# The opening of a feed-forward: three weight sums, the diagonal of r and its spreading in another order

## The chip, the cores and the metric

The kernel runs on one core of a Trainium2 chip. The metric is the device time of one execution in microseconds (us), and the time of a kernel is the median of its runs. In one core, TensorE does the matrix products into PSUM, VectorE and ScalarE read PSUM and work on SBUF, GpSimd (POOL) and SyncE (SP) here issue the DMA transfers. The engines run their own lists of instructions, in order, and wait for each other through semaphores. There is no planner: the order of each list is written out by hand.

## The reference

One layer of an encoder on two sequences with the same weights: 16 meta tokens, 256 prompt tokens and 1024 sample tokens, 1296 columns in all, each a vector of 1024.

```python
h = h + 0.5 * swiglu(rmsnorm(h, ffn1_norm), ffn1_w_gate, ffn1_w_up, ffn1_w_down)   # 1024 -> 2816 -> 1024
h = h + token_mixing(rmsnorm(h, mix_norm), ...)                                     # recurrence and convolution
h = h + 0.5 * swiglu(rmsnorm(h, ffn2_norm), ffn2_w_gate, ffn2_w_up, ffn2_w_down)
y = rmsnorm(h, final_norm)[:, 16:]
# swiglu(x, g, u, d) = (silu(x @ g) * (x @ u)) @ d
# rmsnorm(x, w) = x * rsqrt(mean(x * x) + 1e-6) * w
```

Everything is float32.

## The kernel before, in words

The state H stands in SBUF as 8 rows of 128 channels by 1296 columns. Both feed-forwards are written by the same functions `ffn(i, lo, ...)`, one in each engine's list, with i = 0 (all 1296 columns) and i = 1 (the 16 meta columns left out, 1280). Each runs over NF = 22 slices m of 128 hidden channels. For a slice, the gate and the up product are computed together as a 2 by 2 block product in Strassen's manner (Winograd's form): the columns of H in two halves, the 1024 input channels in two halves, the gate and the up weights as A11, A12, A21 and A22. That takes seven products P1 to P7 in place of eight, with sums of weights S1 to S4 and sums of inputs T1 to T4 as operands. So that float32 accuracy is kept, each operand is split into a rounded high part (ScalarE casts it) and the low part that is left (VectorE subtracts it), and each product is made of high x high, high x low and low x high: 4 blocks x 3 parts x 2 column quarters = 24 matmuls, at L769.

The list `SEQ` (L70) gives the order of the products, and every engine's `ffn` walks over it with the counter q. For slices 0 and 1, whose work is mixed, it is: 0 (0,P2), 1 (0,P1), 2 (1,P2), 3 (1,P1), 4 (0,P6), 5 (1,P6), 6 (0,P5), 7 (1,P5), 8 (0,P7), 9 (1,P7), 10 (0,P3), 11 (0,P4), 12 (1,P3), 13 (1,P4). From 14 on each slice has its seven in turn. This stretch 0 to 13 is the opening: in it the inputs themselves are still to be made. What each engine does in it:

- VectorE (L1896 to L1974). At step q: `take_product` adds product q - 1 from PSUM into QT (for P1, ScalarE's `copy_s1` copies it and `take_product` of P2 follows), `lo_of(q + 2)` makes the low part of the weights two products ahead (L1779), and then comes what the step has of its own: low parts of inputs (`p1_low` to `p7_low`, L1703 and L1701, four instructions each), sums of inputs (`t1_sums` to `t4_sums`, L1706), and `weight_sums` (S1 to S4, L1676 to L1684, one 128x512 instruction each; `sum_made` counts them, and `SUM_AT` says which count belongs to which sum). For slice 1 the sums have no buffer of their own: S1 is written over A21, S4 over A12, and S2 and S3 into quarters of QT[1].
- ScalarE (L1247 to L1277). `x_parts` casts the high parts of the inputs (L1131, L1133) and makes scaled copies (L1146, L1155); `cast(q + 2)` (L1206) casts the weights; it may run three products ahead at most, the ring of AW has three places.
- TensorE (L751 to L777). Product q waits for its low part of weights, for the inputs if m = 0, and for the take of product q - 3, whose PSUM banks it uses.
- The norm. The factors r = 1 / rms of the columns are not put into the inputs: the products are scaled with them afterwards (`scale_gate`, `scale_up`). In the second feed-forward the squares of H are summed over the rows by VectorE (`add_square`, L1622) and over the channels by TensorE (`row_sums`, L708). VectorE makes the mean (`mean_squares`), ScalarE its root (`roots`, L1084 and L1085), VectorE the inverse and a matrix DIAG that has r on the diagonal of each block of 128 columns (`inverse_and_diagonals`, L1589). TensorE multiplies DIAG with ones (`spread_r`, L720), which puts r on all 128 partitions, in three pieces of 512, 512 and 256 columns (the last with the 16 meta columns if i = 0, L728). The pieces go to the small PSUM banks 1, 0, 1 (`R_BANKS`), so the third needs the bank of the first. VectorE copies each piece to R (`r_back`, L1608).
- SyncE (L446 to L461) loads the weights of slice m + 2 into the place of slice m when the last readers of it are through: for the gate weights of slice 2 these are the low parts of P1 and P2 and the sum S4 of slice 0; for its up weights the low part of (0,P4).

Of the kernel before, what the change touches and what calls it, by code (L numbers as in the profile page):

```python
# [14 lines left out]
META = 16  # L15
# [5 lines left out]
KD = D // P  # L21
DFF = 2816
NF = DFF // P
# [60 lines left out]
MADE = ("S1", "S2", "S3", "S4")  # L84
SUM_AT = {x: n for n, x in enumerate([(m, s) for m in range(NF) for s in (MADE if m != 1 else ("S3", "S1", "S2", "S4"))])}
AT_TILE = {"P1": range(0, 4), "P2": range(16, 20), "P6": (6, 7, 22, 23), "P5": range(8, 12), "P7": range(24, 28),
# [120 lines left out]
def encoder(nc, x_prompt, x_sample, meta_tokens, ffn1_norm, ffn1_w_gate, ffn1_w_up, ffn1_w_down, mix_norm,  # L207
# [3 lines left out]
    with ctx:  # L211
# [445 lines left out]
        def _(pe):  # L657
# [61 lines left out]

            def spread_r(n, lo):  # L720

                pe.wait_ge(diag_ready, n + 1)
                diag = T1 if n == 1 else DIAG
                for b, (c0, c1) in zip(R_BANKS, COL_PIECES):
                    bank = small_piece(b)
                    mm = nc.tensor.matmul(bank[:, 0:c1 - c0], ones[:], diag[:, META + c0:META + c1], start=True, stop=True)  # L726
                    if c1 == DATA and not lo:
                        mm = nc.tensor.matmul(bank[:, c1 - c0:c1 - c0 + META], ones[0:META, :], diag[0:META, 0:META],  # L728
                                              start=True, stop=True)
                    mm.then_inc(c_full[b], 1)  # L730
# [15 lines left out]
            def ffn(i, lo):  # L746
# [5 lines left out]
                for q_, (m, p) in enumerate(SEQ):  # L752
# [23 lines left out]
                    if (m, p) == (1, "P7"):  # L776
                        spread_r(norm, lo)  # L777

# [288 lines left out]
        def _(act):  # L1067
# [53 lines left out]

            def x_parts(i, lo, gain):

# [11 lines left out]
                def begin():  # L1135
                    if i:
                        act.wait_ge(t_full[1], OUT_T[1] + 4)
                    else:
                        act.wait_ge(t_free[0], 7)
                        act.wait_ge(t_free[1], 6)  # L1140
                    for kk in range(KH):
                        cast("P2", kk, H[:, kk + KH, lo:lo + hw], g(kk + KH))
                    for kk in range(KH):
                        cast("P1", kk, H[:, kk, lo:lo + hw], g(kk))
                    for kk in range(KH):
                        nc.scalar.activation(tile_f(T1_LOW[kk])[:, 0:hw], H[:, kk, lo:lo + hw], ACT.Copy,  # L1146
                                             scale=g(kk)).then_inc(x_scaled, 1)
                    if i:
                        squared(2, KD - 1, META)
# [34 lines left out]
            def ffn(i, lo, gain, after_half):  # L1184
# [61 lines left out]

                for q in range(2):  # L1247
                    cast(q)
                later = x_parts(i, lo, gain)
                for q, (m, p) in enumerate(SEQ):  # L1250
# [4 lines left out]
                    if q in later:  # L1255
                        later[q]()
                    if q == 7:
                        roots(2 * i, lo)
# [275 lines left out]
        def _(dve):  # L1534
# [66 lines left out]

            def r_back(n, lo):

                for b, (c0, c1) in zip(R_BANKS, COL_PIECES):
                    bank = small_piece(b)
                    if c1 == DATA and not lo:
                        nc.vector.tensor_copy(R[:, 0:META], bank[:, c1 - c0:c1 - c0 + META])
                    nc.vector.tensor_copy(R[:, META + c0:META + c1], bank[:, 0:c1 - c0]).then_inc(c_free[b], 1)  # L1608
# [78 lines left out]
            def ffn(i, lo, gain, start, after_half):  # L1687
# [93 lines left out]
                def take_product(m, p):  # L1781
# [4 lines left out]
                    if p == "P2":  # L1786
                        dve.wait_ge(s1_copied, i * NF + m + 1)
                        ins = tt(q0, bank, q2, ALU.add)  # L1788
                    if p == "P6":
                        ins = tt(q1, bank, q2, ALU.add)  # L1790
                    if p == "P5":
# [110 lines left out]
                for q, (m, p) in enumerate(SEQ):  # L1902
# [20 lines left out]
                    if q == 2:  # L1923
                        start(2)
                        weight_sums(i, 1, ("S3", "S1", "S2", "S4"))
                        t4_sums()
                    if q == 3:
                        p6_low()
                    if q == 4:
                        p5_low()  # L1930
                    if q == 5:
                        t3_sums()
                    if q == 6:
                        p7_low()
                    if q == 7:
                        p3_low()
                    if q == 8:
                        p4_low()
                    if q == 9:
                        inverse_and_diagonals(2 * i, lo)  # L1940
                    if q == 10:
                        r_back(2 * i, lo)
                    if q == 11:
# [95 lines left out]
            def tokens_start(step):  # L2039
# [3 lines left out]
                if step == 0:  # L2043
                    mean_squares(0, 0)
                if step == 1:
                    weight_sums(0, 0, MADE[2:4])

# [300 lines left out]
            for n in range(KD):  # L2348
# [3 lines left out]
                tt(H[:, n, META:T], SET[n % 2][:, 0:DATA], RESIDUAL[n], ALU.add).then_inc(t_free[n % 2], 1)  # L2352
                if n:
                    add_square(2, n - 1, META)

            def sums_start(step):
                if step == 0:
                    add_square(2, KD - 1, META)
                if step == 1:
                    dve.wait_ge(t_full[0], OUT_T[0] + 4)  # L2360
                    weight_sums(1, 0, MADE[0:2])
                    dve.wait_ge(t_full[1], OUT_T[1] + 4)
                    weight_sums(1, 0, MADE[2:4])
                if step == 2:
# [52 lines left out]
```

## Time and profile before

| | us |
|---|---|
| three runs | 2500.34, 2506.38, 2508.54 |
| median of them | 2506.38 |
| profiled execution, its own time | 2509.91 |
| its span, first to last instruction | 2507.9 |
| TensorE busy | 2395.4 |
| VectorE busy | 1783.7 |
| ScalarE busy | 804.4 |
| opening of the first feed-forward | about 27 to 104 |
| opening of the second feed-forward | about 1631 to 1711 |

The profile is of one execution. Its times count from the start of the span; the matmuls' ends are modelled. "PE" is TensorE's matmuls, "PEld" its weight loads, "DVE" VectorE, "ACT" ScalarE, "POOL" GpSimd, "SP" SyncE. A row of the list of instructions in order of time has start, duration (us), engine, line, operation, written tile <- read tiles, shape and count, where several alike that follow each other are merged; in brackets, if the engine was idle before it, for how long and what ended that. The granted clock is TensorE's, as a share of its full 2.4 GHz; 0.50 is 1.2 GHz.

### The profile page before, as it was taken

To read this page: it belongs to the slowest core of one execution; us is meant where nothing else is said; L and a number is where in the kernel's file an instruction comes from. 1 tells how busy PE (TensorE), PEld (TensorE's weight loads), DVE (VectorE), ACT (ScalarE), POOL (GpSimd) and SP (SyncE) were. 2 spreads that over 40 slices of the span, in tenths; PEclk is the share of its full clock that TensorE was granted. 3 is DMA by queue.
4 is the path that set the end of the run, shared out by engine and by line. 5 is a ranking of instruction groups with operands and counts; after the bars stand their busy time and mean duration, and the time that the engine had idled before them with its cause. 6 is when DMAs were issued, how large, how long until landed. Compare 5 with 4: busy or idle time off the path is not lost.

```text
span 2507.9 us, 36715 instructions
## 1 busy us (share of the span) xinstructions
PE 2395.4 (96%) x15203; PEld 2279.0 (91%) x15203; DVE 1783.7 (71%) x2199; ACT 804.4 (32%) x1090; POOL 348.0 (14%) x579
## 2 busy tenths in 40 slices
PE   6999999999999999999999789979999999999998
PEld 6899999999999988888888667769999999999998
DVE  6876767677575558979888875497767677765764
ACT  6422222223333423323232433252222222333342
POOL 2112121113111100000000000102222111221110
PEclk8999999999999999999999898989999999999999
DMA  6345464548766410110111211315464544586652
GB/s 222 120 138 167 137 160 100 119 92 239 277 223 219 156 62 26 45 36 28 33 38 36 98 42 58 123 31 163 139 169 140 135 108 108 138 290 210 227 180 103
DMA packets 244389, 322.14 MB, mean 128 GB/s; under 512 B 13569, under 2 KB 196801, under 8 KB 244225
## 3 DMA queue, kind: packets, MB, share of 16 engines
q0 software_dynamic: 54448, 189.18, 25.4%
q1 hardware_dynamic: 189776, 130.63, 17.1%
q8 instruction: 120, 1.97, 0.3%
q14 instruction: 45, 0.36, 0.0%
HBM read 222.19 MB, written 120.64 MB: 137 GB/s over the span
## 4 chain that ended last, share of the span: by engine, by line
PE 83%; DVE 10%; DMA 2%; issue 2%; ACT 2%; SPq 0%; POOL 0%; DVEq 0%; ACTq 0%; POOLq 0%
PE PS L769 41%; PE PS L805 18%; PE PS L675 18%; PE PS L853 2%; DMA WLF<-in_ffn_w_down 1%; DVE COUT L2199 1%; DMA AR<-in_ffn_w_up 1%; DVE WL L1543 1%; ACT XB L1133 1%; DVE XEF L1706 0%; PE PS L879 0%; PE PS L743 0%; PE PS L726 0%; DVE HR L1703 0%; PE PS L981 0%
## 5 line engine op out<-in xcount | busy, mean ns | idle before, releaser
L769 PE MATMUL PS<-XB,AW 128*128 128x324 f32 (+1 forms) x5280 | 960.8, 312 | 24.6 <-DVE QT L1788 9.7
L769 PEld LDWEIGHTS PS<-XB,AW 128*128 128x128 f32 x5280 | 828.1, 189 | 26.6 <-issue 21.1
L805 PE MATMUL PS<-XB,WH 128*128 128x324 f32 (+1 forms) x1792 | 342.3, 313 | 13.4 <-DVE UD L1873 5.0
L769 PE MATMUL PS<-HR,AW 128*128 128x324 f32 (+1 forms) x1408 | 322.8, 310 | 0.0
L805 PEld LDWEIGHTS PS<-XB,WH 128*128 128x128 f32 x1792 | 285.2, 190 | 17.0 <-DVE H L1871 5.7
L769 PEld LDWEIGHTS PS<-HR,AW 128*128 128x128 f32 x1408 | 237.6, 189 | 0.0
L675 PE MATMUL PS<-XH,WH 128*128 128x512 f32 (+2 forms) x864 | 229.8, 375 | 4.2 <-issue 2.5
L675 PE MATMUL PS<-XL,WH 128*128 128x512 f32 (+2 forms) x864 | 220.0, 363 | 0.0
L675 PE MATMUL PS<-XH,WL 128*128 128x512 f32 (+2 forms) x864 | 219.1, 362 | 0.0
L1206 ACT ACTIVATE AW<-AR 128x512 fp32r<-128x512 f32 x136 | 85.6, 632 | 387.4 <-PE PS L769 381.4
L805 PE MATMUL PS<-XB,WL 128*128 128x324 f32 (+1 forms) x896 | 206.1, 311 | 0.0
L1543 DVE TENSOR_TENSOR WL<-WR,WH 128x1024 fp32r<-128x1024 f32 (+2 forms) x129 | 140.2, 1089 | 92.1 <-ACT WH L1230 68.9
L1206 ACT ACTIVATE AW<-AS 128x512 fp32r<-128x512 f32 x168 | 105.6, 630 | 286.6 <-PE PS L769 274.6
L2199 DVE SCALAR_TENSOR_TENSOR COUT<-GLU,CWT,COUT 128x1311 f32<-128x1311 f32 x120 | 189.5, 1580 | 2.0
L675 PEld LDWEIGHTS PS<-XH,WH 128*128 128x128 f32 x864 | 146.2, 193 | 29.0 <-issue 7.3
L675 PEld LDWEIGHTS PS<-XL,WH 128*128 128x128 f32 x864 | 146.7, 192 | 26.3
L1779 DVE TENSOR_TENSOR AW<-AS,AW 128x512 fp32r<-128x512 f32 x168 | 115.0, 684 | 77.9 <-ACT AW L1206 77.8
L675 PEld LDWEIGHTS PS<-XH,WL 128*128 128x128 f32 x864 | 146.0, 191 | 26.1
L769 PE MATMUL PS<-XE,AW 128*128 128x324 f32 (+1 forms) x704 | 161.8, 311 | 0.0
L1230 ACT ACTIVATE WH<-WR 128x1024 fp32r<-128x1024 f32 (+3 forms) x90 | 83.5, 932 | 225.2 <-DVE WR L1853 132.1
L805 PEld LDWEIGHTS PS<-XB,WL 128*128 128x128 f32 x896 | 151.7, 190 | 0.0
L1841 DVE TENSOR_TENSOR XB<-XBF,XB 128x648 fp32r<-128x648 f32 (+1 forms) x112 | 88.2, 825 | 60.1 <-ACT XB L1238 60.1
(298 smaller groups left out, 3269.5 us busy)
## 6 DMA issues: line engine op xcount, KB each, us to landing
operand_P<-QT POOLq DMA_DIRECT2D x110, 324.0 KB, 3.4
operand_P<-QT POOLq DMA_DIRECT2D x110, 320.0 KB, 3.4
AR<-in_ffn_w_gate SPq DMA_DIRECT2D x44, 512.0 KB, 3.9
AR<-in_ffn_w_up SPq DMA_DIRECT2D x44, 512.0 KB, 8.3
down_sum_E<-in_ffn_w_down POOLq DMA_DIRECT2D x88, 256.0 KB, 7.4
XBF<-operand_P POOLq DMA_DIRECT2D x56, 324.0 KB, 5.5
XBF<-operand_P POOLq DMA_DIRECT2D x56, 320.0 KB, 5.3
WR<-in_ffn_w_down SPq DMA_DIRECT2D x28, 512.0 KB, 4.9
```

Source lines behind the costliest of these rows:

```text
L675: mm = nc.tensor.matmul(SET[s][:, o:o + b - a], wt[:, wat[0], wat[1]:wat[1] + P], x(a, b), start=first and wt is WH and x is xh, stop=last ...
L769: mm = nc.tensor.matmul(PAIR[q_ % 3][:, q, 0:qw], w[:, slot, kk * P:(kk + 1) * P], x[:, q * qw:(q + 1) * qw], start=first, stop=kk == KH - ...
L805: mm = nc.tensor.matmul(bank[:, q, 0:qw], wt[:, slot, col:col + P], x[:, q * qw:(q + 1) * qw], start=opens, stop=last and wt is WL)
L853: mm = nc.tensor.matmul(out, MA[stage][:, a:b], MB[stage][:, a:b], start=True, stop=True)
L1133: nc.scalar.activation(x_high(p, kk)[:, 0:hw], src, ACT.Copy, scale=scale).then_inc(x_cast, 1)
L1206: nc.scalar.activation(AWH[:, low_slot(i, n), :], src, ACT.Copy).then_inc(high_cast, 1)
L1230: nc.scalar.activation(WH[:, slot, 0:n], WR[:, slot, 0:n], ACT.Copy).then_inc(split_hi[slot], 1)
L1543: tt(WL[:, s, 0:n], WR[:, s, 0:n], WH[:, s, 0:n].bitcast(F32), ALU.subtract).then_inc(split_lo[s], 1)
L1779: tt(AWL[:, slot, :], src, AWH[:, slot, :].bitcast(F32), ALU.subtract).then_inc(low_left, 1)
L1841: tt(tile_r(hid_low(j, f))[:, 0:hw], tile_f(hid_low(j, f))[:, 0:hw], tile_r(hid_high(j, f))[:, 0:hw].bitcast(F32), ALU.subtract).then_inc( ...
L2199: stt(COUT[:, 0:COUT_LEN], src, w, COUT[:, 0:COUT_LEN], ALU.mult, ALU.add)\
```

## The change

1. The order of the weight sums. Before, S3 and S4 of slice 0 were made at the head of step 1, ahead of `t2_sums`, and S4 of slice 1 at step 2, ahead of `t4_sums`. Now S3 and S4 of slice 0 come at step 4 behind `p5_low`, and S4 of slice 1 at step 5 ahead of `t3_sums`. `FIRST_SUMS` puts the counts in the new order, and the take of (1,P6), which overwrites S2 of slice 1, waits for that S4.
2. The diagonal of r. `inverse_and_diagonals` goes from step 9 to step 7 of VectorE's list, and ScalarE's `roots` from step 7 to step 5.
3. The spreading of r. TensorE makes two pieces behind product 9 and the third behind product 10. VectorE copies two pieces at step 10 and the third at step 11, in front of `scale_gate(0)`.
4. ScalarE's cast of the weights of product 1 goes behind the four casts of P2's inputs.
5. In the second feed-forward, the square of row 6 is added behind `p2_low` (through `start(-1)`) and no longer ahead of the low part of the first weights, and at step 1 VectorE waits for both banks' last output products at once.

```diff
--- before.py
+++ after.py
@@ -82,7 +82,8 @@
 TAKE_AT = {x: n for n, x in enumerate(TAKES)}
 SUMS = {"P5": 0, "P6": 1, "P7": 2, "P3": 3}
 MADE = ("S1", "S2", "S3", "S4")
-SUM_AT = {x: n for n, x in enumerate([(m, s) for m in range(NF) for s in (MADE if m != 1 else ("S3", "S1", "S2", "S4"))])}
+FIRST_SUMS = [(0, "S1"), (0, "S2"), (1, "S3"), (1, "S1"), (1, "S2"), (0, "S3"), (0, "S4"), (1, "S4")]
+SUM_AT = {x: n for n, x in enumerate(FIRST_SUMS + [(m, s) for m in range(2, NF) for s in MADE])}
 AT_TILE = {"P1": range(0, 4), "P2": range(16, 20), "P6": (6, 7, 22, 23), "P5": range(8, 12), "P7": range(24, 28),
            "P3": range(12, 16), "P4": range(28, 32)}
 B21_LOW, T1_LOW, T2_LOW = (4, 5, 20, 21), range(32, 36), range(36, 40)
@@ -717,11 +718,11 @@
                     mm = nc.tensor.matmul(bank[:, c:c + 1], T1[:, a:a + P], ones[:, 0:1], start=True, stop=True)
                 mm.then_inc(c_full[0], 1)
 
-            def spread_r(n, lo):
+            def spread_r(n, lo, some=slice(0, 3)):
 
                 pe.wait_ge(diag_ready, n + 1)
                 diag = T1 if n == 1 else DIAG
-                for b, (c0, c1) in zip(R_BANKS, COL_PIECES):
+                for b, (c0, c1) in list(zip(R_BANKS, COL_PIECES))[some]:
                     bank = small_piece(b)
                     mm = nc.tensor.matmul(bank[:, 0:c1 - c0], ones[:], diag[:, META + c0:META + c1], start=True, stop=True)
                     if c1 == DATA and not lo:
@@ -774,7 +775,9 @@
                     if (m, p) == (0, "P1") and i:
                         row_sums(norm, lo)
                     if (m, p) == (1, "P7"):
-                        spread_r(norm, lo)
+                        spread_r(norm, lo, slice(0, 2))
+                    if (m, p) == (0, "P3"):
+                        spread_r(norm, lo, slice(2, 3))
 
                 for n, (u, j, d, f) in enumerate(DOWN_STEPS):
                     at_ = j * DH + d
@@ -1119,7 +1122,7 @@
                 c = h * NCH // 2
                 nc.scalar.activation(RS[:, c:c + NCH // 2], RS[:, c:c + NCH // 2], ACT.Sqrt).then_inc(rms_ready, 1)
 
-            def x_parts(i, lo, gain):
+            def x_parts(i, lo, gain, second_weights):
 
                 hw = (T - lo) // 2
 
@@ -1140,6 +1143,7 @@
                         act.wait_ge(t_free[1], 6)
                     for kk in range(KH):
                         cast("P2", kk, H[:, kk + KH, lo:lo + hw], g(kk + KH))
+                    second_weights()
                     for kk in range(KH):
                         cast("P1", kk, H[:, kk, lo:lo + hw], g(kk))
                     for kk in range(KH):
@@ -1244,9 +1248,8 @@
                     nc.scalar.activation(UD[:, d, 0:hw].rearrange("p (b n) -> p b n", b=2), PAIR[DOWN_BANKS[d]][:, :, 0:qw],
                                          ACT.Copy).then_inc(chain_copied, 1)
 
-                for q in range(2):
-                    cast(q)
-                later = x_parts(i, lo, gain)
+                cast(0)
+                later = x_parts(i, lo, gain, lambda: cast(1))
                 for q, (m, p) in enumerate(SEQ):
                     at_ = None if m < 2 else ORDER.index(p)
                     if q and SEQ[q - 1][1] == "P1":
@@ -1254,7 +1257,7 @@
                     cast(q + 2)
                     if q in later:
                         later[q]()
-                    if q == 7:
+                    if q == 5:
                         roots(2 * i, lo)
                     if i == 0 and q == 14:
                         bounds()
@@ -1599,9 +1602,9 @@
                 inverse_and_diagonals(n, lo)
                 r_back(n, lo)
 
-            def r_back(n, lo):
-
-                for b, (c0, c1) in zip(R_BANKS, COL_PIECES):
+            def r_back(n, lo, some=slice(0, 3)):
+
+                for b, (c0, c1) in list(zip(R_BANKS, COL_PIECES))[some]:
                     bank = small_piece(b)
                     if c1 == DATA and not lo:
                         nc.vector.tensor_copy(R[:, 0:META], bank[:, c1 - c0:c1 - c0 + META])
@@ -1787,6 +1790,8 @@
                         dve.wait_ge(s1_copied, i * NF + m + 1)
                         ins = tt(q0, bank, q2, ALU.add)
                     if p == "P6":
+                        if m == 1:
+                            dve.wait_ge(sum_made, made_at(i, 1, "S4") + 1)
                         ins = tt(q1, bank, q2, ALU.add)
                     if p == "P5":
                         dve.wait_ge(chain_taken, taken_at(i, m, "s16") + 1)
@@ -1922,24 +1927,27 @@
                         t2_sums()
                     if q == 2:
                         start(2)
-                        weight_sums(i, 1, ("S3", "S1", "S2", "S4"))
+                        weight_sums(i, 1, ("S3", "S1", "S2"))
                         t4_sums()
                     if q == 3:
                         p6_low()
                     if q == 4:
                         p5_low()
+                        weight_sums(i, 0, ("S3", "S4"))
                     if q == 5:
+                        weight_sums(i, 1, ("S4",))
                         t3_sums()
                     if q == 6:
                         p7_low()
                     if q == 7:
                         p3_low()
+                        inverse_and_diagonals(2 * i, lo)
                     if q == 8:
                         p4_low()
-                    if q == 9:
-                        inverse_and_diagonals(2 * i, lo)
                     if q == 10:
-                        r_back(2 * i, lo)
+                        r_back(2 * i, lo, slice(0, 2))
+                    if q == 11:
+                        r_back(2 * i, lo, slice(2, 3))
                     if q == 11:
                         scale_gate(0)
                     if q == 12:
@@ -2042,8 +2050,6 @@
                     nc.vector.tensor_copy(masks[:], MS[:]).then_inc(pad_set, 1)
                 if step == 0:
                     mean_squares(0, 0)
-                if step == 1:
-                    weight_sums(0, 0, MADE[2:4])
 
             def into_mixing(u):
                 for k in INTO_SUMS.get(u, ()):
@@ -2350,17 +2356,18 @@
                     split(OUT_SLOTS[n + 2], LATE * P)
                 tile(n % 2)
                 tt(H[:, n, META:T], SET[n % 2][:, 0:DATA], RESIDUAL[n], ALU.add).then_inc(t_free[n % 2], 1)
-                if n:
+                if 0 < n < KD - 1:
                     add_square(2, n - 1, META)
 
             def sums_start(step):
+                if step < 0:
+                    add_square(2, KD - 2, META)
                 if step == 0:
                     add_square(2, KD - 1, META)
                 if step == 1:
-                    dve.wait_ge(t_full[0], OUT_T[0] + 4)
+                    for b in range(2):
+                        dve.wait_ge(t_full[b], OUT_T[b] + 4)
                     weight_sums(1, 0, MADE[0:2])
-                    dve.wait_ge(t_full[1], OUT_T[1] + 4)
-                    weight_sums(1, 0, MADE[2:4])
                 if step == 2:
                     mean_squares(2, META)
```

## Rows read from the trace of the kernel before

**Rows 1.** The page, part 1: busy time, share of the span, instructions.

```profile
PE 2395.4 (96%) x15203; PEld 2279.0 (91%) x15203; DVE 1783.7 (71%) x2199; ACT 804.4 (32%) x1090; POOL 348.0 (14%) x579
```

**Rows 2.** Chain of waits, 20 to 110 us: start, length, engine, tile, line.

```profile
81.71 3.83 PE PS L726 x6
```

**Rows 3.** Instructions in order of time, TensorE, first feed-forward.

```profile
45.79 0.88 PE L769 MATMUL PS<-XB,AW 128*128 128x324 f32 x2 [4.74 <-DVE QT L1788]
...
53.61 0.64 PE L769 MATMUL PS<-XB,AW 128*128 128x324 f32 x2 [1.91 <-DVE XE L1701]
...
81.71 3.83 PE L726 MATMUL PS<-DIAG,ones 128*128 128x512 f32 x6 [4.92 <-DVE DIAG L1585]
...
85.47 0.39 PE L728 MATMUL PS<-DIAG,ones 16*128 16x16 f32 x2
```

**Rows 4.** Instructions in order of time, TensorE, second feed-forward.

```profile
1659.53 0.53 PE L769 MATMUL PS<-XB,AW 128*128 128x320 f32 x2 [2.88 <-DVE XE L1701]
...
1687.22 4.63 PE L726 MATMUL PS<-DIAG,ones 128*128 128x512 f32 x6 [6.35 <-DVE DIAG L1585]
```

**Rows 5.** Stretches: length, busy PE, PEld, DVE, ACT, POOL (instructions), clock, DMA share, GB/s.

```profile
45.70:48.00 2.30, 2.21 (x8) 2.24 (x9) 2.27 (x4) 0.00 (x0) 0.00 (x0) 0.50 0.00 0
...
74.00:76.80 2.80, 2.79 (x19) 2.53 (x18) 2.80 (x5) 0.87 (x2) 0.00 (x0) 1.00 0.00 0
...
81.70:85.80 4.10, 4.09 (x9) 1.86 (x9) 3.38 (x5) 0.00 (x0) 0.00 (x0) 0.65 0.50 148
...
1655.00:1660.00 5.00, 2.12 (x15) 1.88 (x14) 5.00 (x7) 3.32 (x6) 0.00 (x0) 1.00 0.00 0
...
1690.00:1695.00 5.00, 5.00 (x25) 4.30 (x24) 1.14 (x3) 0.00 (x0) 0.00 (x0) 0.77 0.37 108
```

**Rows 6.** Instructions in order of time, VectorE, first feed-forward.

```profile
48.21 0.69 DVE L1684 TENSOR_TENSOR AR<-AR,QT 128x512 f32<-128x512 f32 x1
...
65.83 3.06 DVE L1701 TENSOR_TENSOR HR<-H,XB 128x648 fp32r<-128x648 f32 x4
...
70.14 3.30 DVE L1703 SCALAR_TENSOR_TENSOR HR<-H,COL,XB 128x648 fp32r<-128x648 f32 x4
...
80.18 1.47 DVE L1585 TENSOR_TENSOR DIAG<-ident,RS 128x1280 f32<-128x1280 f32 x1
...
83.82 0.69 DVE L1608 COPY R<-PS 128x512 f32<-128x512 f32 x1
...
89.74 0.83 DVE L1799 TENSOR_TENSOR QT<-PS,QT 128x648 f32<-128x648 f32 x1 [3.33 <-PE PS L769]
...
93.24 0.83 DVE L1802 TENSOR_TENSOR QT<-PS,QT 128x648 f32<-128x648 f32 x1 [0.65 <-PE PS L769]
```

**Rows 7.** Instructions in order of time, VectorE, second feed-forward.

```profile
1675.90 3.28 DVE L1703 SCALAR_TENSOR_TENSOR HR<-H,COL,XB 128x640 fp32r<-128x640 f32 x4
...
1689.33 0.69 DVE L1608 COPY R<-PS 128x512 f32<-128x512 f32 x1
...
1695.73 0.82 DVE L1799 TENSOR_TENSOR QT<-PS,QT 128x640 f32<-128x640 f32 x1 [3.42 <-PE PS L769]
...
1699.20 0.82 DVE L1802 TENSOR_TENSOR QT<-PS,QT 128x640 f32<-128x640 f32 x1 [0.64 <-PE PS L769]
```

**Rows 8.** Instructions in order of time, ScalarE, both feed-forwards.

```profile
62.56 0.64 ACT L1206 ACTIVATE AW<-AS 128x512 fp32r<-128x512 f32 x1 [2.93 <-PE PS L769]
...
69.69 1.28 ACT L1084 ACT_TABLE_LOAD   x1
...
1634.69 2.97 ACT L1146 ACTIVATE XEF<-H,COL 128x640 f32<-128x640 f32 x4
```

**Rows 9.** Instructions in order of time, VectorE, first S1 of slice 2.

```profile
101.57 0.69 DVE L1676 TENSOR_TENSOR AS<-AR 128x512 f32<-128x512 f32 x1
```

**Rows 10.** Loads into the weight buffer AR, 36 to 125 us.

```profile
DMA to landing us min/median/max: 3.7/4.0/9.9
```

## What the change should do to the time

> **What bounds the kernel now.** I read the page's busy times first, then the chain of waits over the opening of the first feed-forward, then TensorE's own idle times there and in the second one, and last VectorE's order of work with start times. TensorE is busy 96% of the span [rows 1]; between the openings it hardly stops, so a change to the openings is worth what it takes out of TensorE's stops there, and a microsecond saved behind them is carried to the end, because everything later is released by semaphores and not by a clock. The chain through the opening runs over VectorE's work up to the diagonal of r and then over the spreading of r, 3.83 us in one piece [rows 2]. TensorE stops in front of products 3 and 4 and of the spreading: 4.74, 1.91 and 4.92 us in the first feed-forward, each time for a VectorE instruction [rows 3]; in the second the last two are 2.88 and 6.35 us [rows 4]. In the list of VectorE's instructions the reader should look for the gaps: from the inputs of the fifth product to the first copy of r there is none, and the first gaps are 3.33 and 3.42 us, right behind the last copy [rows 6, 7]. So up to the first copy of r VectorE is the bound, and behind it TensorE is.
>
> I number products from 0 by their place in SEQ: 4 is (0,P6), the fifth; 8 and 9 are (0,P7), (1,P7); 10 is (0,P3), 11 is (0,P4).
>
> **The moved sums.** Each is one 128x512 subtraction or addition, 0.69 us, some 0.6 us start to start (the one at 48.21 of [rows 6]). Two leave the place ahead of the t2 sums and one leaves the place ahead of the t4 sums, so the inputs of the fifth product come 3 x 0.6 = 1.8 us sooner, and product 4 starts at 53.6 - 1.8 = 51.8 and at 1659.5 - 1.8 = 1657.7 [rows 3, 4]. The same three come back behind p5_low and at the head of step 5, before p7_low. The input of product 8 is therefore ready when it was before: 65.83 + 0.8 = 66.7 [rows 6]. TensorE, which would be there at 51.8 + 4 x 3.5 = 65.8, stops some 0.9 us, and ends product 9 at 66.7 + 7.0 = 73.7, a microsecond or two sooner than before. Nothing of this reaches the end by itself: VectorE's total up to the first copy of r is unchanged, and TensorE has to wait for the diagonal anyway. Value by itself: 0, at most the 1.8 us if VectorE were not the bound. SyncE's load of the gate weights of slice 2 waits for S4 of slice 0, so it is issued some 17 us later, about 58.7; its sums are first made at 101.57 [rows 9], so it costs nothing. The new wait of VectorE for S4 of slice 1 before it takes (1,P6) is on an instruction already issued in order on the same engine: 0.
>
> **The diagonal.** At step 7 it stands behind p3_low instead of behind the takes of product 8. In the first feed-forward p3_low ends at 70.14 + 3.30 = 73.4, the inverse and the diagonal take 1.9 us (the diagonal 1.47, four small instructions the rest), so it is ready at 75.3 instead of 81.65 [rows 6]. In the second, without the meta column: 1675.90 + 3.28 + 1.8 = 1681.0 instead of 1687.2 [rows 4, 7]. ScalarE's root must be there: it moves two steps forward, with its 1.28 us table load in the first feed-forward, into the 2.93 us in which ScalarE stood idle ahead of the cast for product 8 [rows 8]; without that cover the 1.7 us would go on to the casts for product 8 and its input, where TensorE already waits 0.9 us. Everything VectorE does behind it (takes of products 7, 8 and 9, p4_low, three low parts) comes 1.9 us later than in the order before, until the place where the diagonal used to be. There the two orders meet again: **the first copy of r starts at 83.8 and 1689.3 in both** [rows 6, 7].
>
> **The spread in two parts.** Before, the third piece needed the bank of the first, so TensorE stood in the spreading of r until VectorE's first copy, with products 10 and 11 both behind it. Now two pieces go, then product 10, then the third piece. Six records took 3.83 us at a granted clock of 0.65 [rows 3, 5], 2.5 us at full clock for five half-passes of 512 columns, so 0.5 us each: the first two pieces 2.0 us, the third 0.5 and in the first feed-forward 0.4 more for the meta columns [rows 3]. TensorE: diagonal 75.3, two pieces to 77.3, product 10 to 80.8. It needs the low part of its weights, which VectorE has at 75.3 + 0.7 + 0.7 = 76.7. Then TensorE waits for the first copy of r, which ends at 83.82 + 0.69 = 84.5: a pause of 3.7 us. In the second: 1681.0, 1683.0, 1686.5, and a pause of 3.5 us to 1690.0.
>
> **The sum without the clock.** The end of product 11 is seen where VectorE takes it: 93.24 and 1699.20 before [rows 6, 7]. From the end of the meta columns (85.86) to the take of product 10 (89.74) a product takes 3.9 us to be seen. After: 84.5 + 0.1 + 0.9 + 3.9 = 89.4, a gain of 3.8. In the second: 1690.0 + 0.1 + 0.6 + 3.9 = 1694.6, a gain of 4.6. It is more there because the half clock had kept the second piece, and so the third, back behind the copy (1.1 us), and the head of product 10 was slow (the last of [rows 5]). Together 8.4 us, and in essence it is product 10 moved from behind VectorE's bound to before it, twice.
>
> **The clock.** The new pauses of 3.5 to 3.7 us lie between two sorts that the trace shows. After 4.92 us of idling the next 4.1 us ran at a mean of 0.65, 4.09 x 0.35 = 1.4 us lost [rows 3, 5]; behind the 6.35 us the five microseconds from 1690 ran at 0.77, 1.15 us lost, with more ahead of it; after 2.88 us the clock stayed at 1.00 [rows 4, 5]. Half means 0.276 us per matmul instead of 0.147 (8 in 2.21 us, 19 in 2.79 us). Before, most of the lost time lay under the wait for VectorE; now it falls on the third piece and product 11, where TensorE is the bound. Bounds per opening: 0 and 3.5 us (all of product 11 at half). I take 1.3, near the rows of 1.15 and 1.4 since the pause is nearer to 4.9 than 2.9 us in its effect on what followed. Net: 8.4 - 2.6 = **5.8 us**.
>
> A rule speaks against splitting a stop in two. The Trainium skill, "TensorE: Matmul & The Clock Gate", section "HAM oscillation — how this bites in real kernels", says that short bursts of matmuls between waits pay the return of the clock anew at every wait. By it product 10, a burst between two waits, would be slow as well; that is the third rival below. The trace agrees so far as the product between the waits of 4.74 and 1.91 us began at 0.50 [rows 5].
>
> **Openings' heads.** ScalarE's second cast goes behind the four casts of P2. In the second feed-forward P2 then starts 0.5 us sooner and the square is added after it, but p1_low waits for the scaled copies behind all eight casts [rows 8], whose number is the same: 0. In the first the head was held by the constants, and the cast had been free there; p1_low waits for the store of H: 0, at worst 0.6 if that store came earlier.
>
> **Against the shown times.** The profiled run took 2509.91 us (span 2507.9 and 2.0 around it): 2509.9 - 5.8 = 2504.1. The median of the runs is 2506.38, 3.5 below it, so I predict 2500.6. No change means within 0.3%, 7.5 us.
>
> **Rivals.**
> 1. The clock holds through both pauses: gain 8.4, 2498.0. For it: 2.88 us did no harm. Against: 4.74 and 4.92 did. Chance 0.18.
> 2. Something in VectorE's list makes the first copy of r late, by 1 to 2 us per opening: gain 2 to 4, about 2503.4. For it: nothing there has slack. Against: the work is the same, nothing new is waited for. 0.10.
> 3. The clock stays low through product 10 as well. Diagonal 75.3, pieces to 79.3 (4.0), product 10 to 85.9 (24 x 0.276 = 6.6), third piece 1.3, half of product 11 slow, 3.9 + 1.6: seen at 92.7, 0.5 gained. In the second 1681.0 + 4.0 + 6.6 + 0.9 + 5.5 = 1698.0, 1.2 gained: 2504.7. It would need a drop at a pause of 1.6 us; one of 1.91 had it. 0.12.
> 4. Slower: as 3, but the low clock lasts over product 11 and into the next. Product 11 at half: 75.3 + 4.0 + 6.6 + 1.3 + 6.6 + 0.4 = 94.2 against 93.24, 1.0 lost; 1681.0 + 4.0 + 6.6 + 0.9 + 6.6 + 0.4 = 1699.5 against 1699.2, 0.3 lost; and 3.1 us for each further product at half. From about all of product 11 on it is a loss; with one product more in each opening 1.3 + 6.2 = 7.5 slower, 2513.9. Against: no stretch at half in the trace went over so much work. 0.03.
> 5. The change doesn't do what it says: the second slice's A21 and A22 are reloaded 1.9 us later and needed 3 us sooner. First use is at 101.57 [rows 9], issue goes to 81.8, the longest landing was 9.9 [rows 10]: 91.7 against 98, so 6 us are left. If not, the gain is eaten: 2506.4. 0.02.
> The forecast has 0.55.
>
> **Range and chances.** Model and measurement (the three runs lie 8.2 us apart) give the forecast 2497 to 2504; rivals 1 to 3 stretch it to 2495 to 2506. Faster by over 0.3% is below 2498.9: a third of the forecast, a good half of rival 1, little of the others, 0.32. Slower by over 0.3%: rival 4 and what I don't see, 0.05. The rest, 0.63, is within.
>
> **What would show it.** In the profile after: the diagonal near 75.3 and 1681.0, product 4 near 51.8 and 1657.7, two pieces of r and product 10 before a pause of about 3.6 us that ends with the first copy of r at 84.5 and 1690.0; the takes of product 11 near 90.7 and 1695.9. It is wrong if the first copy moves by over 1 us, if that pause is absent, or if the clock behind it is at 1.00 or stays low beyond product 11.

## The result

| | runs | median, us | lowest to highest |
|---|---|---|---|
| before | 7 | 2500.54 | 2498.18 to 2508.54 |
| after | 7 | 2493.99 | 2492.47 to 2497.44 |

The ratio is 0.9971, with a 95% interval of 0.9957 to 0.9984: 7.3 us less (4.0 to 10.8). The change is faster by more than its interval and by just under the 0.3% that I had set as the limit of "no change". The forecast gain was 5.8 us, the forecast time 2500.6 in a range of 2495 to 2506. The time lies 1.0 us below the range.

The profile after (a span of 2492.3 us) has the openings as follows. TensorE's instructions in order of time, of these the ones in front of which it stood idle, from product 3 on in the first opening and from the diagonal on in the second:

```profile
45.23 0.59 PE L770 MATMUL PS<-XB,AW 128*128 128x324 f32 x2 [3.56 <-DVE QT L1791]
...
52.33 0.53 PE L770 MATMUL PS<-XB,AW 128*128 128x324 f32 x2 [1.75 <-DVE XE L1704]
...
67.33 0.53 PE L770 MATMUL PS<-XB,AW 128*128 128x324 f32 x2 [0.48 <-DVE HR L1704]
...
75.85 1.98 PE L727 MATMUL PS<-DIAG,ones 128*128 128x512 f32 x4 [1.18 <-DVE DIAG L1588]
...
85.03 0.67 PE L727 MATMUL PS<-DIAG,ones 128*128 128x256 f32 x2 [3.61 <-DVE R L1611]
...
1676.76 1.98 PE L727 MATMUL PS<-DIAG,ones 128*128 128x512 f32 x4 [1.00 <-DVE DIAG L1588]
...
1685.85 0.67 PE L727 MATMUL PS<-DIAG,ones 128*128 128x256 f32 x2 [3.59 <-DVE R L1611]
...
```

VectorE in the same view: the diagonal, the first copies of r and the take of product 11, in the first opening and, from 1685 on, in the second:

```profile
74.33 1.47 DVE L1588 TENSOR_TENSOR DIAG<-ident,RS 128x1280 f32<-128x1280 f32 x1
...
84.21 1.27 DVE L1611 COPY R<-PS 128x512 f32<-128x512 f32 x2
...
91.36 0.83 DVE L1807 TENSOR_TENSOR QT<-PS,QT 128x648 f32<-128x648 f32 x1 [2.58 <-PE PS L770]
...
1685.02 1.28 DVE L1611 COPY R<-PS 128x512 f32<-128x512 f32 x2
...
1690.08 0.82 DVE L1807 TENSOR_TENSOR QT<-PS,QT 128x640 f32<-128x640 f32 x1 [0.59 <-PE PS L770]
```

And the stretches of product 10 and of the five microseconds behind the late stop, in both openings (columns as in [rows 5]):

```profile
77.90:81.40 3.50, 3.50 (x24) 3.25 (x22) 3.50 (x5) 0.00 (x0) 0.00 (x0) 1.00 0.00 0
1678.80:1682.20 3.40, 3.40 (x24) 3.20 (x22) 3.40 (x5) 0.00 (x0) 0.00 (x0) 1.00 0.00 0
...
85.00:90.00 5.00, 4.97 (x21) 4.64 (x22) 3.74 (x6) 0.00 (x0) 0.00 (x0) 0.66 0.76 220
1686.00:1691.00 5.00, 5.00 (x34) 4.95 (x35) 4.38 (x7) 0.90 (x2) 0.00 (x0) 1.00 0.73 212
```

Three things are to be seen against [rows 3, 4, 6, 7]. The single stop of 4.92 us ahead of the diagonal is now one of 1.18 us and, 7 us later, one of 3.61 us, with two pieces of r and all of product 10 between them (24 matmuls in 77.9 to 81.4, clock 1.00); in the second opening 6.35 us became 1.00 and 3.59. The late stop ends with VectorE's first copy of r, as the chain of waits has it:

```profile
83.68 0.60 DVE AW L1782
84.28 0.61 DVE R L1611
84.89 0.14 issue
85.03 0.67 PE PS L727 x2
85.70 0.32 PE PS L729 x2
86.02 24.00 PE PS L770 x150
```

And the clock behind the same stop was 0.66 in the first opening and 1.00 in the second.

**A measure that leaves the rest out.** The two profiled executions differ by 15.6 us in span, twice what the timed runs give. 7.6 us of it lie in the two openings. In the profile before, TensorE also stood 5.03 us in the second feed-forward's down projection (at 2270.09), shortly after VectorE had waited 6.75 us for a load of weights (2265.46):

```profile
2265.46 1.23 DVE L1853 TENSOR_TENSOR WR<-WR,WLF 128x1024 f32<-128x1024 f32 x1 [6.75 <-DMA WLF<-in_ffn_w_down]
...
2270.09 1.44 PE L805 MATMUL PS<-XB,WH 128*128 128x320 f32 x4 [5.03 <-DVE UD L1873]
```

In the profile after, the stop at the same place (2257.80) is 1.73 us. It comes and goes whatever the kernel: in the profiles of the runs below it is 4.18 us with the copies at step 9, 4.45 us in the second profile with the first copy at step 8, 1.61 and 1.78 us in two others, and under 1 us in the other six, that of the changed kernel's second run among them. The time from the end of slice 2 in the second feed-forward to the end of the program is 776.3 to 777.2 us in the three profiles with a stop of over 4 us and 767.9 to 772.6 us in the other nine.

So I measure each opening from the start of `p1_low` (VectorE's work from which on it has hardly a gap) to three marks: the start of the first copy of r, the take of product 11, and the take of (2,P4), the end of slice 2, from which on the next slices take 24.95 us each in the first feed-forward and 24.63 us in the second, whatever the kernel. All in us, first opening / second opening; the last column is the sum of both gains at (2,P4).

| kernel | ratio to before (95%) | first copy | take of 11 | take of (2,P4) | gain |
|---|---|---|---|---|---|
| before | 1 | 51.18 / 53.63 | 60.60 / 63.50 | 92.69 / 95.17 | |
| after | 0.9971 (0.9957 to 0.9984) | 50.93 / 53.31 | 58.08 / 58.37 | 90.16 / 90.06 | 7.6 |
| after, again | 0.9974 (0.9962 to 0.9987) | 50.93 / 53.31 | 59.28 / 59.91 | 91.37 / 91.59 | 4.9 |
| sums only | 1.0008 (0.9995 to 1.0021) | 51.09 / 53.50 | 60.61 / 63.26 | 92.69 / 94.94 | 0.2 |
| diagonal only | 1.0006 (0.9993 to 1.0019) | 51.06 / 53.45 | 62.11 / 64.21 | 94.20 / 95.88 | -2.2 |
| split only | 1.0002 (0.9984 to 1.0020) | 51.21 / 53.56 | 61.89 / 62.73 | 93.98 / 94.41 | -0.5 |
| diagonal and split | 0.9974 (0.9964 to 0.9984) | 51.05 / 53.45 | 59.48 / 61.04 | 91.56 / 92.72 | 3.6 |
| casts and square only | 1.0000 (0.9985 to 1.0015) | 51.21 / 53.63 | 60.66 / 63.35 | 92.74 / 95.03 | 0.1 |
| copies at step 9 | 0.9951 (0.9935 to 0.9968) | 48.85 / 51.25 | 55.41 / 57.71 | 86.54 / 88.00 | 13.3 |
| first copy at step 8 | 0.9935 (0.9921 to 0.9949) | 46.76 / 49.20 | 55.53 / 57.84 | 86.32 / 87.63 | 13.9 |
| the same, again | 0.9956 (0.9942 to 0.9969) | 46.77 / 49.19 | 55.54 / 57.84 | 86.32 / 87.62 | 13.9 |
| the same, old sums | 0.9942 (0.9929 to 0.9956) | 46.88 / 49.32 | 55.65 / 57.96 | 86.43 / 87.76 | 13.7 |

The column of the first copy is VectorE's list and repeats to 0.3 us wherever its order up to there has the same instructions. What is left to chance stands behind it. The kernels were timed on several chips, each beside runs of the kernel before on the same chip.

### The profile page after: what moved, and what is told of

Same layout as the page of the kernel before. It is cut to its first block, busy times and chain, and to the rows that moved or that the text cites. A ratio compares the mean times of both kernels' runs of the same rounds, so it can differ in the third digit from the quotient of the medians.

```text
span 2492.3 us, 36724 instructions
## 1 busy us (share of the span) xinstructions
PE 2389.7 (96%) x15203; PEld 2275.8 (91%) x15203; DVE 1782.6 (72%) x2199; ACT 804.4 (32%) x1090; POOL 347.8 (14%) x579
## 4 chain that ended last, share of the span: by engine, by line
PE 83%; DVE 10%; ACT 2%; issue 2%; DMA 2%; SPq 0%; POOL 0%; DVEq 0%; ACTq 0%; POOLq 0%
PE PS L770 41%; PE PS L808 18%; PE PS L676 18%; PE PS L856 2%; DMA WLF<-in_ffn_w_down 1%; DVE COUT L2205 1%; DMA AR<-in_ffn_w_up 1%; ACT XB L1136 1%; PE PS L882 1%; DVE XEF L1709 0%; DVE WL L1546 0%; PE PS L984 0%; DVE HR L1706 0%; DVE AW L1782 0%; DVE XE L1704 0%
```

## The experiments

Theory A is the prediction's: VectorE is the bound up to the first copy of r, and the gain is product 10, carried from behind that copy to before it. Its rivals are named in the expectations.

**The parts by themselves.** The weight sums alone, with the waits for both banks' output products that stand beside them in part 5:

```diff
-SUM_AT = ... (MADE if m != 1 else ("S3", "S1", "S2", "S4")) ...
+FIRST_SUMS = [(0, "S1"), (0, "S2"), (1, "S3"), (1, "S1"), (1, "S2"), (0, "S3"), (0, "S4"), (1, "S4")]
...
                     if q == 4:
                         p5_low()
+                        weight_sums(i, 0, ("S3", "S4"))
                     if q == 5:
+                        weight_sums(i, 1, ("S4",))
                         t3_sums()
...
```

> Only the three weight sums are moved; diagonal, root, spreading, casts and squares as before. Read per opening: from the start of p1_low to VectorE's take of product 11; before 60.6 us and 63.5 us, after the whole change 58.1 and 58.4. Theory A (VectorE is the bound up to the first copy of r, and the three sums only change place in its list): product 4 starts 1.8 us sooner, but the diagonal stays where it was, so the openings last 60.6 and 63.5 (1 us either way for the clock) and the ratio is 1.000. Theory B (the earlier inputs of the fifth product are worth their 1.8 us, since TensorE is the bound behind them): 58.8 and 61.7, ratio 0.9985.

Measured: 60.61 and 63.26, ratio 1.0008. Theory B falls, as its 0.9985 lies outside the interval. Product 4 did start 1.9 us sooner after p1_low (19.05 instead of 20.97), and the stop ahead of the diagonal grew by as much as was saved before it:

```profile
52.68 0.54 PE L770 MATMUL PS<-XB,AW 128*128 128x324 f32 x2 [0.60 <-DVE XE L1702]
67.68 0.53 PE L770 MATMUL PS<-XB,AW 128*128 128x324 f32 x2 [0.48 <-DVE HR L1702]
82.60 3.94 PE L727 MATMUL PS<-DIAG,ones 128*128 128x512 f32 x6 [7.57 <-DVE DIAG L1586]
```

These are TensorE's stops with the sums moved alone: 7.57 us in place of the 4.92 of [rows 3].

The diagonal and the root alone:

```diff
-                    if q == 7:
+                    if q == 5:
                         roots(2 * i, lo)
...
                     if q == 7:
                         p3_low()
+                        inverse_and_diagonals(2 * i, lo)
...
-                    if q == 9:
-                        inverse_and_diagonals(2 * i, lo)
```

> Only the root and the diagonal come two steps sooner; the spreading in one go, the sums as before. Theory A: the first two pieces of r are made before 79 us on the scale of the profile before, but the third still waits for the first copy, which stays where it was, with products 10 and 11 behind it: openings 60.3 and 62.4, that is 1.4 us in all, ratio 0.9995. Theory C (the diagonal was the bound, the order of the pieces is beside the point): most of the gain, openings near 58.5 and 58.9, ratio 0.997.

Measured: 62.11 and 64.21, ratio 1.0006. Theory C falls: 6 us of earliness of the diagonal are worth nothing while the third piece stands ahead of product 10. TensorE made two pieces at once, and then stood for the first copy:

```profile
76.48 1.98 PE L726 MATMUL PS<-DIAG,ones 128*128 128x512 f32 x4
85.56 1.22 PE L726 MATMUL PS<-DIAG,ones 128*128 128x256 f32 x2 [7.10 <-DVE R L1608]
```

My number for theory A (60.3 and 62.4) was 1.8 us too low in both openings. The third piece took 1.22 us instead of 0.67, and the granted clock was 0.56 and 0.51 in the five microseconds from there (85.5 and 1692.7): behind stops of 7.10 and 5.76 us, what the earlier diagonal gave, the clock took from product 10.

The split alone:

```diff
                     if (m, p) == (1, "P7"):
-                        spread_r(norm, lo)
+                        spread_r(norm, lo, slice(0, 2))
+                    if (m, p) == (0, "P3"):
+                        spread_r(norm, lo, slice(2, 3))
...
                     if q == 10:
-                        r_back(2 * i, lo)
+                        r_back(2 * i, lo, slice(0, 2))
+                    if q == 11:
+                        r_back(2 * i, lo, slice(2, 3))
...
```

> Only the spreading and the copying of r are split (third piece behind product 10); the diagonal as before at step 9. Theory A: TensorE gets the diagonal at about 81.7 on the scale of the profile before, so it makes two pieces, product 10 and the third piece without a wait: the same work one behind the other, openings 60.6 and 63.2, ratio 1.000. Theory D (the stop for the first copy alone was the cost): 0.7 to 1.3 us less in each opening, ratio 0.999.

Measured: 61.89 and 62.73, ratio 1.0002: nothing that can be told from 0; the two openings miss theory A's numbers by 1.3 to one side and 0.5 to the other. The third piece no longer waits, but the diagonal comes at 49.04, so late that there is nothing to be put into the stop. The clock explains the misses in part: in the four microseconds from the diagonal on it was 0.50 in the first opening, against 0.65 before, and 0.57 in the second, against 0.50. Theory D's ratio of 0.999 lies inside the interval, so the timing doesn't exclude it; against it is the first opening, which got longer.

Both together, without the sums, the casts and the squares:

> Diagonal and root two steps sooner and the spreading split, but the weight sums, casts and squares as before. Theory A: product 9 ends later than with the sums moved (about 76.8 instead of 74.6 on the scale of the profile before), but product 10 still ends before the first copy of r, so the openings are as after the whole change, 58.1 and 58.4, the first up to 1.3 us shorter since the pause in front of the third piece is 2.3 us and not 3.6 and the clock may hold: ratio 0.9965 to 0.9975. Theory B: 1.8 us longer in each opening than with the sums moved, ratio 0.9985.

Measured: 59.48 and 61.04, ratio 0.9974, the ratio of the whole change (0.9971 and 0.9974). So the change is these two parts, neither of which shows a gain by itself. Theory B is out a second time: the third piece comes at 51.87 and 54.28, only 0.1 us later than with the sums moved (51.75 and 54.14), and what the take of product 11 is later by is the clock. My guess that the clock would hold in the first opening was wrong in its ground already: the pause is 3.62 us and not 2.3. Product 9 did not end late, as product 4 began at full clock here (its first two matmuls took 0.54 us) and at half in the profile before (0.64 in [rows 3]), though the pause ahead of it was 2.19 us here and 1.91 us there. And the clock stood at 0.50 behind the pause, in both openings.

```profile
85.64 1.19 PE L726 MATMUL PS<-DIAG,ones 128*128 128x256 f32 x2 [3.62 <-DVE R L1610]
...
1697.49 1.19 PE L726 MATMUL PS<-DIAG,ones 128*128 128x256 f32 x2 [3.58 <-DVE R L1610]
85.50:90.50 5.00, 4.86 (x16) 4.20 (x17) 3.92 (x6) 0.00 (x0) 0.00 (x0) 0.50 0.80 228
1697.40:1702.40 5.00, 4.91 (x17) 4.76 (x18) 3.70 (x5) 0.00 (x0) 0.00 (x0) 0.50 0.78 227
```

Part 4 and the square of part 5 alone (ScalarE's second cast behind the four of P2's inputs; the square of row 6 behind p2_low). Of the edit, the casts:

```diff
-                for q in range(2):
-                    cast(q)
-                later = x_parts(i, lo, gain)
+                cast(0)
+                later = x_parts(i, lo, gain, lambda: cast(1))
...
```

> The kernel before with the last two parts of the change alone: ScalarE's second cast behind the casts of P2's inputs, the square of row 6 behind p2_low. Theory A: product 0 of the second feed-forward starts 0.5 us sooner, product 1 waits for p1_low, which waits for ScalarE's scaled copies: nothing, ratio 1.000. Rival G (the start of the second opening is on the path): 0.5 us, and p1_low starts 0.5 us sooner counted from the last output row, ratio 0.9998, to be told only by the marks in the trace.

Measured: ratio 1.0000. In the second opening TensorE's stop ahead of product 0 is 3.98 us instead of 4.50, and that ahead of product 1 is 1.17 instead of 0.64: what was gained is waited for one product later, and p1_low starts 5.42 us after product 0 instead of 4.90. Rival G falls.

**The clock.** The changed kernel once more:

> The changed kernel once more, beside the two that follow. Theory A with the clock left to chance behind the pause of 3.6 us: up to the third piece of r the openings repeat (third piece 18.5 and 9.1 us behind the start of p1_low's and the diagonal's marks, that is at 51.7 and 54.1 after p1_low), and from there to the take of product 11 they last between 4.2 and 7.6 us, by where the granted clock falls. Ratio 0.997. If the clock behind the pause is fixed by the kernel, 6.3 and 4.2 us again as in its first profile.

Measured: up to the third piece the same to 0.01 us (51.75 and 54.14), and then 7.53 and 5.77 us to the take of product 11, where the first profile had 6.33 and 4.23. So the clock behind the pause isn't fixed by the kernel. The two stretches of five microseconds from the third piece on, whose clock was 0.66 and 1.00 in the first profile:

```profile
85.00:90.00 5.00, 4.71 (x15) 4.05 (x16) 4.07 (x7) 0.00 (x0) 0.00 (x0) 0.50 0.83 238
1690.70:1695.70 5.00, 4.94 (x22) 4.92 (x23) 3.66 (x5) 0.00 (x0) 0.00 (x0) 0.66 0.80 227
```

At full clock the path from the third piece to the take of product 11 takes 4.23 us in the second opening (seen once); in the first, where the meta columns come on top, I estimate 4.7 from that. The six pauses of 3.58 to 3.62 us (this kernel twice, diagonal and split once, two openings each) then cost 1.6, 2.8, 2.9 and 0, 1.5, 2.5 us: 1.9 on average.

**An earlier copy.** If theory A holds, the copy is what has to move. The copies of pieces one and two at step 9:

```diff
-                    if q == 10:
+                    if q == 9:
                         r_back(2 * i, lo, slice(0, 2))
```

> The changed kernel, with VectorE's copies of the first two pieces of r at step 9 instead of step 10, so ahead of the two takes of product 9 and one low part (2.1 us). Theory A: the copy comes at 48.9 and 51.2 us after the start of p1_low instead of 50.9 and 53.3, the pause of TensorE in front of the third piece is 1.5 us instead of 3.6 and the clock mostly holds: 2 us and up to 1.5 us of clock less in each opening, ratio to the kernel before 0.9950 (0.9945 to 0.9960). Rival F (VectorE's own load behind r is the next bound: takes, scaling and sums of slice 2 fill it): at most 1 us less in each opening, ratio 0.9965 to 0.997.

Measured: first copy at 48.85 and 51.25, a pause of 1.54 and 1.52 us, ratio 0.9951. The gain in the openings is 13.3 us, nearly the sum of the 4.1 and 5.1 us of the change at full clock and twice 2.1 from the copy. Both clocks held:

```profile
83.22 0.67 PE L727 MATMUL PS<-DIAG,ones 128*128 128x256 f32 x2 [1.54 <-DVE R L1611]
...
83.00:88.00 5.00, 4.78 (x30) 4.45 (x31) 4.96 (x10) 0.00 (x1) 0.00 (x0) 1.00 0.52 148
1679.40:1684.40 5.00, 4.93 (x33) 4.91 (x34) 4.97 (x8) 0.69 (x2) 0.00 (x0) 1.00 0.55 159
```

The first copy alone at step 8, right behind p4_low:

```diff
                     if q == 8:
                         p4_low()
+                        r_back(2 * i, lo, slice(0, 1))
                     if q == 10:
-                        r_back(2 * i, lo, slice(0, 2))
+                        r_back(2 * i, lo, slice(1, 2))
```

> The changed kernel, with VectorE's copy of the first piece of r alone at step 8, behind p4_low: ahead of four takes and two low parts (4.1 us). Theory A: the first copy ends before TensorE has done product 10, so the third piece follows without a stop; then the low part for product 11 is the last to come, 1 us. The pause of 3.6 us and the clock's fall behind it go: TensorE is 2.5 to 3 us ahead in each opening, and the clock gives another 1 to 1.5 us: ratio to the kernel before 0.9945 (0.994 to 0.996). Rival F: TensorE then stops behind products 12 to 16 for VectorE instead, ratio no better than with the copies at step 9 or than the change, 0.9965 to 0.997.

Measured: ratio 0.9935, the lowest of all and just below the range that I had given it. The pause ahead of the third piece is gone, and product 11 waits 0.81 and 1.11 us for the low part of its weights, as forecast. But of the 2.1 us by which the copy is earlier again in each opening, only 0.2 and 0.4 reach the take of (2,P4) (13.9 instead of 13.3 in all), and the take of product 11 is even 0.1 us later than with the copies at step 9. VectorE has no gap in front of that take in either kernel; but with the copies at step 9 TensorE had no further stop up to the end of slice 2, and now it stands for VectorE's low parts, once in each opening and once more in the first:

```profile
83.18 0.56 PE L770 MATMUL PS<-XB,AW 128*128 128x324 f32 x2 [0.81 <-DVE AW L1782]
105.22 0.57 PE L770 MATMUL PS<-XB,AW 128*128 128x324 f32 x2 [0.40 <-DVE AW L1782]
...
87.60 1.51 DVE L1815 TENSOR_TENSOR QT<-QT,R 128x1296 f32<-128x1296 f32 x1
89.02 0.83 DVE L1807 TENSOR_TENSOR QT<-PS,QT 128x648 f32<-128x648 f32 x1
```

So rival F holds for this last step: VectorE's own work behind r is the next bound.

The changed kernel was timed on the same chip beside it: eleven runs of 2495.20 to 2507.01 us, median 2497.50, against five of 2485.63 to 2489.58, median 2486.66. The slowest run with the early copy is 5.6 us faster than the fastest of the change.

The two last runs set that kernel beside one that has the weight sums, casts and squares in the old places:

> The changed kernel with the first copy of r at step 8, once more, beside the next. From the start of p1_low to VectorE's take of (2,P4), 86.3 and 87.6 us as before; ratio to the kernel before 0.9935 to 0.995. The mark itself is fixed by VectorE's list, so it should repeat to 0.3 us: no clock is left to chance in it.

> First copy of r at step 8, diagonal at step 7, spreading split, but the three weight sums (and the casts and squares) in the old places. Theory A: with the early copy, the path behind the diagonal is TensorE's, and there product 9's end counts. In the first opening product 9 ends 44.2 us after the start of p1_low and no longer ahead of the diagonal (42.6), so the pieces, product 10 and product 11 come 1.6 us later, less the 0.8 us for which product 11 waited anyway: the mark at (2,P4) at 87.1 in the first, 1 us later in the second at most, ratio 0.0002 to 0.0008 above the kernel beside it. Rival (the sums are worth nothing in any order): 86.3 and 87.6, the same ratio.

Measured: 0.9956 (forecast 0.9935 to 0.995) and 0.9942, intervals that overlap; at (2,P4) 86.32 and 87.62 against 86.43 and 87.76. The marks repeat to 0.01 us, as forecast. Theory A's guess of 0.8 us for the sums was wrong: with the third piece 1.3 us later (49.28 after p1_low, against 47.97) 0.1 us is all that is left at (2,P4), since TensorE's lead runs into VectorE's list there in both. The moved sums are worth at most 0.2 us an opening in every order that was run. The two timings of the kernel with the early copy are 0.9935 and 0.9956: 11 to 16 us less than before, on two chips. Against the change that is 4 to 10 us more; both its intervals lie below the change's two ratios.

## Why the prediction was wrong

**What failed is the last step, "Against the shown times".** It took the median of the three runs shown, 2506.38, as the level. The median of the seven runs beside the changed kernel, of which those three are the first, is 2500.54; that of 33 more, on chip 6, is 2502.56, of 23 on chip 11 it is 2505.13, and of nine on chip 9 it is 2501.35. The level of the seven less the forecast gain of 5.8 us is 2494.7, 0.8 us from what was measured. The three runs lay 8.2 us apart, with two of them near the upper end, and the range went only 5.6 us below the forecast. It had to hold what the three runs leave open of their own median together with what the clock leaves open of the gain: the lowest of the three, 2500.34, less rival 1's 8.4 is 2491.9. On chip 11 the changed kernel's median was 2497.50, inside the range: whether the time was met hung on the level of the runs beside it. Where a spread of this size can come from, the profiles show: the one that the forecast started from has the long stop in the down projection (5.03 us), and the three profiles with over 4 us of it run 4 to 9 us longer behind the openings than the other nine. Whether the single timed runs differ by this stop is not shown.

**The clock, mis-sized.** 1.3 us per opening; the runs give 0 to 2.9 and 1.9 on average. One of my own signs of being wrong, a clock of 1.00 behind the pause, came in the second opening of the profile after. Rival 1 (it holds) came true in one pause of six. Rival 3 (it stays low through product 10) did not: product 10 ran at 1.00 in both openings of the profile after. The rule that I set against the change, from the Trainium skill, "TensorE: Matmul & The Clock Gate", section "HAM oscillation — how this bites in real kernels", that short bursts between waits pay anew, agrees with what followed the second of the two waits in five cases of six, and not with what followed the first, of 1.18 and 1.00 us: there the clock was 1.00 through product 10.

**The sum without the clock**, 3.8 + 4.6. The first opening gained 60.60 - 58.08 = 2.5 us with 1.6 us lost to the clock, 4.1 in all; the second 5.1 with none lost. So 9.2 instead of 8.4: the first copy came 0.3 us sooner in each opening than I had it, and in the second product 11 was seen 4.2 us behind the start of the third piece, not 4.5. With the measured terms the sum is 9.2 - 3.8 = 5.4; the two profiles of the changed kernel, each with its own draw of the clock, show 7.6 and 4.9. The two errors in the terms, 0.8 and 1.2 us, nearly cancel: that the gain of 5.8 came close to the measured 7.3 (4.0 to 10.8) is in part luck.

**VectorE as the bound**: shown. First copy at 50.93 and 53.31 after p1_low against 51.18 and 53.63 (I had it unchanged; the moved sums alone and the earlier diagonal alone each bring 0.1 to 0.2 us of it, the split at most 0.1, and why stays open). The diagonal came at 42.52, forecast 42.7; the pause was 3.61 and 3.59 us, forecast 3.7 and 3.5. Rival 2, a late first copy, did not come about, nor did 4, a slower kernel, or 5: VectorE made the first sums of slice 2 (from 99.69 in the profile after) without a wait for a load.

**The sums, 0, and the heads, 0**: shown to within 0.2 us an opening, each by a run of its own. That product 8 would wait for its input 0.9 us was forecast; it is 0.48 and 0.56.

## What to carry to other kernels

When one engine is the bound up to a point, work of the other engine is gained only by carrying it across that point: here one product per opening, which took both an earlier diagonal and a split spreading, and neither alone. Then ask what holds the point itself, here one copy of 0.6 us behind 4 us of takes and low parts, while TensorE stood still for the copy alone; moving that was worth as much again. And before a time is forecast, set the spread of the runs shown against the gain: a gain can be right to a microsecond or two and its time wrong by six.

## What the runs showed of the hardware

The same pause of TensorE, 3.58 to 3.62 us, in the same place of two kernels cost from 0 to some 2.9 us afterwards, by where the granted clock fell; behind the pauses of 1.00 to 1.18 us ahead of the diagonal the first two pieces of r took 1.98 us each time, which is full clock, and behind those of 1.54 and 1.52 us with the copies at step 9 it stood at 1.00. I had counted on one price for a pause, not on a draw. Shortening the pause from 3.6 to 1.5 us gave back 2.1 us and the clock's 1.9 on average, so here the second was worth nearly as much as the first.

Nor does the length of a pause alone settle it. Ahead of product 4, in the first opening, the clock was 0.54 behind 1.91 us in the profile before and 1.00 behind 2.19 us in that of diagonal and split together; in the second opening it was 1.00 behind 2.15 us in the profile after and 0.53 behind 2.15 us with the copies at step 9.
